# Query-key weight products of an mLSTM layer made in sixteen units, spread over the stages of another network

## The diff under test

The product and the folded gate weights of a head are made in four units of 128 rows each, 16 units in all. A unit is four fp32 matmuls of 512 columns (`qk_product`) and eight fp32 matmuls of 32 columns (`fold_product`) on unsplit weights in buffers of their own. ScalarE reads both results out in its program order and stores them to HBM. Units 0 to 15 stand in the stages ahead of the mLSTM heads. In the heads, W is loaded as one block and split by GpSimd like any other weight, so a head has one such block in place of two and a third for gate weights; `product_of` is gone. The low part of the convolved x is made by GpSimd, between the splits. The buffer for DMA descriptors is set to 512 bytes.

```diff
...
+    xm = [("split", f"xm{h}", blocks(w_in[:, 512 * h:512 * h + 512])) for h in range(4)]
+    made = [("made", f"qk{h}", np.zeros((1, P, BLK), np.float32)) for h in range(4)]
+    seq += [xm[0], xm[1], made[0], xm[2], made[1], xm[3], made[2], made[3]]
...
+                if raws[r] == "made":
+                    sp.wait_ge(qk_stored, 64 * (source[r] + 1))
+                    sp.wait_ge(w_split, r - RAW + 1)
+                    sp.dma_start(wraw[:, r % RAW], d_qk[source[r]]).then_inc(w_full[r % RAW], 16)
+                    sent["dma"] += 1
+                    continue
...
+        def load_query(e, u):
+
+            e.dma_start(query_w[:, u % 2].rearrange("p k c -> p (k c)"), A["wqt"][u]).then_inc(query_in[u % 2], 16)
+
+        def load_key(e, h):
+            e.dma_start(key_w[:].rearrange("p k t -> p (k t)"), A["wkt"][h]).then_inc(key_in, 16)
+            e.dma_start(qk_gate_w[:].rearrange("p a k c -> p (a k c)"), A["gqk"][h]).then_inc(qk_gate_in, 16)
+
+        def qk_product(pe, u, bank_, ks=range(4)):
+
+            if ks[0] == 0:
+                pe.wait_ge(query_in[u % 2], 16 * (u // 2 + 1))
+                if u % 4 == 0:
+                    pe.wait_ge(key_in, 16 * (u // 4 + 1))
+                if u:
+                    pe.wait_ge(fold_read, u)
+            for k in ks:
+                o = pe.matmul(ps[:, bank_], query_w[:, u % 2, k], key_w[:, k], start=k == 0, stop=k == 3)
+            if ks[-1] == 3:
+                o.then_inc(qk_made, 1)
+
+        def fold_product(pe, u, bank_):
+
+            m = u % 4
+            if m == 0:
+                pe.wait_ge(gate_scaled, u // 4 + 1)
+            pe.wait_ge(qk_read, u + 1)
+            for a in range(2):
+                for k in range(4):
+                    w = key_w[:, k, P * m:P * m + P] if a else query_w[:, u % 2, k]
+                    o = pe.matmul(ps[:, bank_, :GW], w, qk_gate_w[:, a, k], start=a == 0 and k == 0, stop=a == 1 and k == 3)
+            o.then_inc(fold_made, 1)
+
+        def qk_read_out(act, u, bank_):
+
+            h, m = u // 4, u % 4
+            if m == 0:
+                act.wait_ge(qk_gate_in, 16 * (h + 1))
+                act.activation(qk_gate_w[:, 1], qk_gate_w[:, 1], ACT.Copy, scale=KS).then_inc(gate_scaled, 1)
+            if u:
+                act.wait_ge(qk_stored, 16 * u)
+            act.wait_ge(qk_made, u + 1)
+            act.activation(qk_out[:], ps[:, bank_], ACT.Copy).then_inc(qk_read, 1)
+            act.wait_ge(qk_read, u + 1)
+            act.dma_start(d_qk[h, :, T * m:T * m + T], qk_out[:]).then_inc(qk_stored, 16)
+
+        def fold_read_out(act, u, bank_):
+
+            h, m = u // 4, u % 4
+            if m == 0 and h:
+                act.wait_ge(fold_stored, 16 * h)
+            act.wait_ge(fold_made, u + 1)
+            act.activation(fold_out[:, m], ps[:, bank_, :GW], ACT.Copy).then_inc(fold_read, 1)
+            if u + 2 < 16:
+                load_query(act, u + 2)
+            if m == 3:
+                act.wait_ge(fold_read, u + 1)
+                act.dma_start(d_fold[h], fold_out[:].rearrange("p m c -> p (m c)")).then_inc(fold_stored, 16)
+                if h < 3:
+                    load_key(act, h + 1)
...
-                block_of(pe, firsts["w2"][1], 0, hidh, hidl, 1, BLK, mn=KT)
+                block_of(pe, firsts["w2"][1], 0, hidh, hidl, 1, BLK, mn=3)
+                qk_product(pe, 0, 7)
+                block_of(pe, firsts["w2"][1], 0, hidh, hidl, 1, BLK, m0=3, mn=3, tell=False)
+                fold_product(pe, 0, 7)
+                block_of(pe, firsts["w2"][1], 0, hidh, hidl, 1, BLK, m0=6, mn=2, tell=False)
...
+                    if g == 3:
+                        qk_read_out(act, 0, 7)
+                    elif g == 6:
+                        fold_read_out(act, 0, 7)
...
+                    if d:
+                        fold_product(pe, d, 7)
+                    else:
+                        qk_product(pe, 1, 7, range(2))
...
+                    if d < 3:
+                        qk_product(pe, d + 1, 7, range(0 if d else 2, 4))
...
+                    if c == 1:
+                        qk_product(pe, 5, 7)
+                    elif c == 2:
+                        fold_product(pe, 5, 7)
                     state(0, c)
                     if c == 3:
                         merged(1, "Y1")
@@ -1425,6 +1523,12 @@
                 for d in DUOS[1]:
                     added("YC", d)
                 for c in range(1, 7):
+                    if c == 1:
+                        qk_product(pe, 6, 7)
+                    elif c == 2:
+                        fold_product(pe, 6, 7)
+                    elif c == 3:
+                        pe.wait_ge(fold_read, 7)
...
+                qk_product(pe, 7, 6)
                 block_of(pe, firsts["g2"][1], 0, sgh, sgl, 2, D)
+                fold_product(pe, 7, 6)
                 pe.wait_ge(*PE.need(sem("x_ready"), KT))
-                summed_blocks(pe, lambda j: block_of(pe, firsts["wo"][1] + j, 0, hh, hl, KT, 256), squared, added, summed)
+                summed_blocks(pe, lambda j: block_of(pe, firsts["wo"][1] + j, 0, hh, hl, KT, 256), squared, added, summed,
+                              beside=lambda: qk_product(pe, 8, 6))
...
+                    unit = 12 if layer else 8
+                    fold_product(pe, unit, 3)
                     norm_pe(pe)
+                    qk_product(pe, unit + 1, 2)
                     for name, (what, q) in zip(names, order):
                         if name == names[0]:
                             q0 = firsts[name][1]
                             block_by_tile(pe, q0, hh, hl, normed)
+                            pe.wait_ge(qk_read, unit + 2)
...
+                            def between():
+                                pe.wait_ge(*squared.at(6))
+                                fold_product(pe, unit + 1, 1)
+                                if context:
+                                    qk_product(pe, unit + 2, 0)
+                            summed_blocks(pe, last_block, squared, added, summed, beside=between)
...
+                qk_product(pe, 10, 2)
                 q0 = firsts["kvk"][1]
                 block_by_tile(pe, q0, hh, hl, normed)
+                pe.wait_ge(qk_read, 11)
                 block_of(pe, q0 + 1, 0, hh, hl, KT, 256)
                 linear(pe, "kvk", hh, hl, part=(2, 4))
                 block_of(pe, firsts["kvf"][1], 0, hh, hl, KT, P)
+                fold_product(pe, 10, 4)
...
+                load_weights(sp, firsts["qk0"][0])
+                sp.wait_ge(fold_stored, 64)
+                sp.dma_start(folded_w[:].rearrange("p h m c -> p h (m c)"), d_fold.rearrange("h p c -> p h c")).then_inc(*head_gates_in.dma())
+                sp.dma_start(value_gate[:].rearrange("p h m c -> p (h m c)"), A["gv"]).then_inc(*head_gates_in.dma())
                 load_weights(sp, ahead(*names)[0])
 
             @block.gpsimd
             def _(pool):
+                def low(m):
+                    pool.wait_ge(*GP.need(sem("xc_high")))
+                    pool.tensor_tensor(xcl[:, m], xcs[m], xch[:, m].bitcast(F32),
+                                       ALU.subtract).then_inc(*GP.up(sem("xc_ready")))
+                split_weights(pool, firsts["xm1"][1] + 1)
+                low(0)
+                low(1)
+                split_weights(pool, firsts["xm1"][1] + 2)
+                low(2)
+                split_weights(pool, firsts["qk0"][1] + 1)
+                low(3)
+                for h in range(1, HM):
+                    if h + 1 < HM:
+                        split_weights(pool, firsts[f"xm{h + 1}"][1] + 1)
+                    else:
+                        split_weights(pool, firsts["qk2"][1] + 1)
+                    for m in range(4):
+                        low(m)
+                    split_weights(pool, firsts[f"qk{h}"][1] + 1)
                 split_weights(pool, ahead(*names)[1])
...
+                fold_product(pe, 14, 0)
+                qk_product(pe, 15, 1)
                 pe.wait_ge(*inverted2.at(1))
                 for to, sp_, of in ((7, spread2, stat2[:, 2]), (6, spread, stat[:, 1])):
                     if to == 6:
+                        fold_product(pe, 15, 0)
...
-                def product_of(h):
-
-                    q0, open_bank = firsts[f"qk{h}"][1], []
-                    pe.wait_ge(w_cond, firsts[f"gate{h}"][1] + 1)
-                    if h:
-                        pe.wait_ge(*gates_read_by(h))
-                    for half in range(2):
-                        s = (q0 + half) % SPL
-                        wh, wl = (w[:, s].rearrange("p (k c) -> p k c", k=4) for w in (whi, wlo))
-                        pe.wait_ge(w_split, q0 + half + 1)
-                        for n, w in enumerate((wh, wl)):
-                            for g in range(4):
-                                k = 4 * (g // 2) + 2 * half + g % 2
```

(121 more changed lines are left out.)

112 lines of the change are left out of this document (59 added, 53 removed).

## What the kernel has to compute

```python
xconv = jax.nn.silu(xconv.reshape(b, n, D_INNER) + conv_b)
xh = xconv.reshape(b, n, H, DH)                       # H = 4 heads, DH = 512
q = jnp.einsum('bnhd,hde->bhne', xh, w_q)
k = jnp.einsum('bnhd,hde->bhne', xh, w_k) * (DH ** -0.5)
scores = jnp.einsum('bhjd,bhsd->bhjs', qc, kc) * w_intra
gates = (jnp.einsum('bhne,rheg->rbng', q, wq_g) + jnp.einsum('bhne,rheg->rbng', k, wk_g)
         + jnp.einsum('bhne,rheg->rbng', v, wv_g))
```

## Where the time went without the edit

| engine | busy us | share |
|---|---|---|
| TensorE | 2544.9 | 93% |
| VectorE | 1400.9 | 51% |
| ScalarE | 742.9 | 27% |
| GpSimd | 1492.0 | 55% |

### One profiled run, no edit

How to read it: one execution, slowest core, us unless ns; L and a number is a source line. 1 busy time by engine, 2 the same in 40 slices (tenths; PEclk the granted TensorE clock), 3 DMA queues, 4 the chain that set the end, 5 groups by cost and what they waited for, 6 DMA issues and landing times. The chain is left out here.

```text
span 2735.7 us, 36639 instructions
## 1 busy us (share of the span) xinstructions
PE 2544.9 (93%) x15010; PEld 2034.2 (74%) x15010; DVE 1400.9 (51%) x1894; ACT 742.9 (27%) x1387; POOL 1492.0 (55%) x474
## 2 busy tenths in 40 slices
PE   5899778899999999999999988999998999999998
PEld 4677677788887877567888876777676568878787
DVE  7747256775555123557654385766366625231223
ACT  4653422331111122533221112322323423011210
POOL 3663723677776765046777644335264027755574
PEclk9999878999999999999999989999999999999999
DMA  5222225465652222014555413223243336321222
GB/s 239 92 78 70 68 60 236 177 233 217 231 197 92 94 77 77 1 47 185 215 219 211 154 52 129 112 89 115 113 162 121 114 120 261 108 91 62 77 92 77
DMA packets 84046, 353.30 MB, mean 129 GB/s; under 512 B 26680, under 2 KB 38968, under 8 KB 46016
## 3 DMA queue, kind: packets, MB, share of 16 engines
q1 hardware_dynamic: 64752, 233.30, 23.5%
q10 hardware_dynamic: 19152, 117.97, 11.4%
HBM read 316.63 MB, written 34.60 MB: 128 GB/s over the span
## 5 line engine op out<-in xcount | busy, mean ns | idle before, releaser
L493 POOL TENSOR_TENSOR whi<-wraw,con_sb 128x2048 fp32r<-128x2048 f32 x170 | 616.0, 3624 | 1145.6 <-PE ps L549 670.8
L495 POOL TENSOR_TENSOR wlo<-wraw,whi 128x2048 fp32r<-128x2048 f32 x170 | 808.7, 4757 | 13.3
L549 PE MATMUL ps<-hh,whi 128*128 128x512 f32 x952 | 372.5, 391 | 6.0 <-DVE hl L1795 5.0
L549 PE MATMUL ps<-hl,whi 128*128 128x512 f32 x952 | 371.2, 390 | 0.0
L549 PE MATMUL ps<-hh,wlo 128*128 128x512 f32 x952 | 371.0, 390 | 0.0
L549 PEld LDWEIGHTS ps<-hh,whi 128*128 128x128 f32 x952 | 179.2, 188 | 47.6 <-DVE hl L1795 5.4
L2006 DVE TENSOR_TENSOR midl<-rsq,midh 128x512 fp32r<-128x512 f32 x64 | 154.8, 2423 | 113.4 <-ACT midh L1968 113.4
L549 PEld LDWEIGHTS ps<-hh,wlo 128*128 128x128 f32 x952 | 179.1, 188 | 37.4
L549 PEld LDWEIGHTS ps<-hl,whi 128*128 128x128 f32 x952 | 179.2, 188 | 36.7
L549 PE MATMUL ps<-midl,whi 128*128 128x512 f32 x512 | 199.9, 390 | 0.0
L549 PE MATMUL ps<-midh,whi 128*128 128x512 f32 x512 | 199.9, 390 | 0.0
(11 more groups left out here) (486 smaller groups left out, 4984.8 us busy)
## 6 DMA issues: line engine op xcount, KB each, us to landing
wraw<-wst SPq DMA_DIRECT2D x174, 1024.0 KB, 4.8
cond_w<-wcond ACTq DMA_DIRECT2D x68, 1024.0 KB, 4.8
first_w<-wcond SPq DMA_DIRECT2D x8, 1024.0 KB, 19.6
mod_w<-wcond SPq DMA_DIRECT2D x8, 1024.0 KB, 13.5
d_v<-ssb ACTq DMA_DIRECT2D x4, 1536.0 KB, 5.1
d_s<-ssb ACTq DMA_DIRECT2D x4, 1536.0 KB, 5.7
sld<-d_s SPq DMA_DIRECT2D x4, 1536.0 KB, 8.3
vld<-d_v SPq DMA_DIRECT2D x16, 384.0 KB, 3.5
```

The source lines that it names most:

```text
L493: pool.tensor_tensor(whi[:, s], wraw[:, f], C("zero").broadcast_to([P, BLK]), ALU.add).then_inc(sem("w_high"), 1)
L495: pool.tensor_tensor(wlo[:, s], wraw[:, f], whi[:, s].bitcast(F32), ALU.subtract).then_inc(w_split, 1)
L549: o = e.matmul(ps[:, b, :nt], w[:, k, mc], x[:, k0 + k, t0:t0 + nt], start=first and k == 0 and j == 0, stop=final and k == nk - 1 and j == 2)
```

## On the chip

New time over old: 0.9899, so faster.

The changed kernel takes 2711.87 us, the median of four runs (2709.57 to 2717.01), against 2740.87 us before. The ratio is 0.9899, with a 95% interval of 0.9886 to 0.9913: faster by 29 us. The profiled execution took 2709.57 us with a span of 2707.8 us, so the two traces differ by 27.9 us.

What follows compares the result with a forecast made beforehand. TensorE was taken to bound the mLSTM heads; -92 (heads shed) + 86 (units) - 48 (hidden) + 12 (stalls) = -42 us, so about 2699 us, range 2675 to 2727 us.

Steps and rivals of the forecast that it cites:

- What the heads shed: mLSTM heads: 19.8 us of TensorE matmuls per head, 79 us for four, plus most of 13.9 us waits: about 92 us.
- What the units cost and how much is hidden: Stages ahead of the heads: sixteen units cost about 86 us of TensorE, 45 to 50 us hidden in its idle time.
- The norms directly ahead of the heads: Norms ahead of the heads: TensorE idles 11 of 40 us at clock 0.70, counted as room to hide units.
- New stalls in the heads: Head 3: no next x covers the chain of highs, lows and split of W; 12 us charged.
- The named chain: Head 3: ScalarE's high parts, GpSimd's lows at 1.8 us each, then the 8.4 us split of W behind them.
- ScalarE and GpSimd have room otherwise: Beyond head 3's 12 us of stalls, both engines were taken to have room, with no further cost in the sum.
- its worst case: ScalarE's in-order read-outs hold up norms and recurrence: 10 us hidden, 15 us waits, +11 us, about 2752 us; slower 0.07.

## Looking back

### Why the prediction was right, and which of its terms were off

The main cause of the 29 us: the products of the weights stood in the heads, where TensorE is busy nearly all the time. They are now made in sixteen units of 128 rows, of which six stand in the recurrence, where it waited or ran at the low clock. The heads up to the last scores got 65.4 us shorter (356.5 to 291.1 us), while 84 us of matmuls put ahead of them delay the heads by only 33.5 us. Two runs show both halves. With the units left out altogether the kernel took 2674.06 us and reached head 0 at 1625.22 us, as the kernel before does (1625.27 us); the heads were as short as with them (292.4 us). With 24.8 us of the units' matmuls taken out of the recurrence and put into a stretch where TensorE is full, it took 2736.06 us, the time of the kernel before (ratio 0.9992, 0.9982 to 1.0001), and the recurrence ended only 1.0 us earlier, where traces of the same program differ by up to 3.2 us.

Point by point:

- **The forecast** was 2699 us, with 2675 to 2727 us as the range and 0.89 for faster. The time, 2711.87 us, is in the range. The forecast gain was 42 us and the measured one is 29.
- **What the heads shed** was put at 92 us, from 79 us of matmuls and 13.9 us of waits. Leaving out the stalls that came new, the four heads got 26.6, 19.7, 19.9 and 20.0 us shorter, 86 us. The step that failed is that 19.8 us of matmuls were taken for every head, with 3.57 us for each of its two gate parts. That is head 0's second gate part, which came behind a wait of 6.63 us and ran at a granted clock of 0.50. The first gate part takes 1.9 us in every head, the second one 3.57, 1.85, 2.61 and 3.47 us. So the four products took 18.0, 15.9, 17.5 and 17.5 us of matmuls, 69 us in all. The waits in and ahead of them were 15 us, and smaller ones that are gone too make up the rest.
- **What the units cost and how much is hidden** was put at 86 and 48 us, a net of 38 us. Measured are 84 and 50.5 us, a net of 33.5 us. The step was right in sum but not in its places, so that its sum came near is partly luck. The 33.5 us also hold 7.4 us by which a load was late (see below), which no unit's matmuls took. Units 1 to 6 and the product of unit 7, with 35 us of matmuls, cost the recurrence 7.0 us. The norms directly ahead of the heads, which the prediction counted on for their 11 us of idle time, hide little: from the end of MLP 1 on, the fold of unit 13 and units 14 and 15, 12.2 us of matmuls, cost 10.4 us. There each unit waits for ScalarE's read-out of the one before. The trace of the changed kernel has such a wait in front of unit 14, and its product takes 5.81 us in place of 3.6 us (the mean clock from 1628 to 1658.8 us is 0.77). No run separates this wait from the other steps of the norms:

```profile
1633.29 5.81 PE L718 MATMUL ps<-key_w,query_w 128*128 128x512 f32 x8 [3.63 <-ACT fold_out L753]
```

- **New stalls in the heads** were put at 12 us, all in head 3. They are 21 us: 16.6 us in head 3 and 2.1 us in each of heads 1 and 2, where GpSimd's lows delay the next block of xm. This is the term that was mis-sized most, by 9 us. The named chain was the right one, but the prediction left out one wait in it: the transposed values of head 3 also stood 6.9 us for ScalarE. The split of W was the dearer link: with it ahead of the lows the kernel took 2703.86 us, TensorE's 7.5 us wait was gone, and head 3 was 8.8 us shorter.
- **"ScalarE and GpSimd have room otherwise"** was the step that failed outright. ScalarE has room in busy time, but its program is an order, and what it issues behind a read-out is late with it. The load of x for the residual sum was issued behind a unit's read-out and the next weights; with that load first, and nothing else changed, the kernel took 2701.83 us, and the next stage began 7.4 us earlier, counted from the end of the recurrence. The prediction had this kind of loss only in its worst case.
- **The low part of the convolved x on GpSimd** had no term of its own. With it on VectorE again the kernel took 2713.52 us, the same within the spread: head 0 got 9.4 us longer, heads 1 and 2 together 2.7 us and head 3 8.8 us shorter. In head 0 the four operations took VectorE 10.3 us in place of 3.8 us, as two of them coincided with a split on GpSimd.

Put together, the terms measured are -86 for the heads, +84 for the units, -50.5 hidden, +21 for stalls and +4 behind the heads, -27.5 us in all; the traces differ by 27.9 us. The errors of the forecast are thus 9 us of stalls, 6 us that the heads shed less and 4 us behind the heads, which it did not have; the small errors in the units' cost and in what is hidden, 2 and 2.5 us, went the other way. The 4 us behind the heads are open. In the run without units the part from the scores of head 3 to the end is also 3.4 us longer than in the kernel before (757.3 against 753.9 us), so they don't come from the units. Open is too how the hiding in the recurrence divides between idle time and clock. TensorE's idle time there fell by 21.9 us and its mean clock rose from 0.82 to 0.91, but no run changed one without the other.

### What to carry to other kernels

Work that depends on no input data can be moved out of a stage that its engine bounds, even at a higher price per product (here plain fp32 in place of three split products), if the place it goes to has idle time of that same engine. Price a move by the idle time and the clock of the new place, not by its own length, and ask whether the moved work waits there for another engine: the recurrence took 35 us of matmuls for 7.0 us, the norms 12.2 us for 10.4 us. Then look at every in-order program that the moved work passes through. A read-out put in front of an existing load, or four small operations in front of a large one, cost about 7 and 9 us by the traces here, a quarter of the gain or more each, and each is undone by turning an order in one engine's program.

### What the runs showed of the hardware

Plain fp32 matmuls leave two records each, and eight such records of 512 columns take 3.55 us at full clock (0.443 us each, read from the groups that were moved), against 0.23 us from start to start for one fp32r matmul of the same size. So a product in plain fp32 (0.89 us) costs 1.3 times the three fp32r matmuls that stand for it.

A wait can cost more than itself, as the granted clock behind it can be the lower one. The 16 records of a gate part, in the kernel before, take 1.85 us where TensorE was busy just before (first row below). Behind a wait of 6.63 us they take 3.57 us, and behind waits of 2.38, 2.46 and 2.38 us they take 1.85, 2.61 and 3.47 us, each with its own mean clock (last column but two). So the length of the wait alone doesn't decide it:

```profile
1941.89:1943.74 1.85, 1.85 (x17) 0.42 (x16) 0.00 (x0) 1.42 (x2) 0.72 (x1) 1.00 0.00 0
1681.83:1685.40 3.57, 3.57 (x16) 0.60 (x16) 0.00 (x0) 0.00 (x0) 1.49 (x1) 0.50 0.64 229
1772.64:1774.49 1.85, 1.85 (x16) 0.41 (x17) 1.63 (x2) 0.00 (x0) 0.64 (x1) 1.00 0.51 84
1862.30:1864.91 2.61, 2.61 (x17) 0.41 (x17) 1.62 (x2) 0.00 (x0) 1.40 (x1) 0.70 0.54 141
1951.90:1955.37 3.47, 3.46 (x17) 0.59 (x17) 1.64 (x2) 0.00 (x0) 1.59 (x1) 0.53 0.65 236
```

The Trainium skill, "TensorE: Matmul & The Clock Gate", section "What's actually happening", has a clock of two states, 1.2 and 2.4 GHz, of which activity of TensorE releases the faster one. The trace agrees in direction: with units in its gaps the recurrence has a mean clock of 0.91, without them 0.82.

A square sum on VectorE with two inputs in SBUF took 0.69 us where GpSimd was idle and 4.86 us where GpSimd was making the low part of a block (508.56 to 513.18 us). The Trainium skill, "SBUF — State Buffer", section "Who interferes with whom", says that an instruction of VectorE with two SBUF inputs contends with GpSimd's reads of SBUF; the two durations in one stage agree with it, and so do the low parts of the convolved x on VectorE, 8.59 us for two beside a split and 0.94 us each for the next two:

```profile
491.65 0.69 DVE L1826 TENSOR_TENSOR sq<-sq 128x512 f32<-128x512 f32 x1 [0.70 <-ACT sq L1817]
...
508.86 4.86 DVE L1826 TENSOR_TENSOR sq<-sq 128x512 f32<-128x512 f32 x1 [0.70 <-ACT sq L1817]
```
